# Encoder layer on eight cores: seven changes of order on the engines' queues, with the same instructions

**Profiler page.** The page is one execution under the profiler, slowest core; times in us unless marked ns, Lnnn a source line. Parts: engine busy times, 40 slices in busy tenths (PEclk is TensorE's granted clock), DMA queues, the critical chain, the costliest instruction groups (busy, mean ns, idle before and its releaser), DMA issues.

```text
span 548.7 us, 9366 instructions; the slowest of 8 cores (545.5 to 548.7 us)
## 1 busy us (share of the span) xinstructions
PE 517.9 (94%) x3762; PEld 461.0 (84%) x3762; DVE 359.3 (65%) x544; ACT 290.2 (53%) x536; POOL 196.0 (36%) x144
## 2 busy tenths in 40 slices
PE   3999899999999999999999999989999999999993
PEld 3898899999998666777677779989999999999992
DVE  3546663667665455598365179878778778778784
ACT  4677654481114554576344657564644645645554
POOL 0011320200203321000003325577677676676662
PEclk9999999999998999999999999999999999999997
DMA  8983504230202004301200286043544535546412
GB/s 226 312 248 117 147 0 145 87 93 1 78 1 99 1 2 87 72 0 47 108 0 1 78 274 226 12 182 124 222 176 171 231 136 210 190 156 229 154 40 76
DMA packets 15165, 65.29 MB, mean 119 GB/s; under 512 B 1800, under 2 KB 2568, under 8 KB 11410
## 3 DMA queue, kind: packets, MB, share of 16 engines
q1 hardware_dynamic: 15122, 64.69, 35.3%
HBM read 61.51 MB, written 1.05 MB: 114 GB/s over the span
## 4 chain that ended last, share of the span: by engine, by line
PE 76%; DVE 9%; ACT 8%; DMA 2%; issue 2%; SPq 1%; POOL 0%; ACTq 0%; DVEq 0%
PE pair L930 22%; PE pair L743 14%; PE pair L680 12%; PE pair L1000 11%; PE pair L778 5%; PE pair L901 4%; PE pair L697 4%; PE pair L788 3%; DMA sina<-in_sin_a 2%; ACT xtok L1040 1%; DVE pair L1427 1%; ACT w_hi L1026 1%; PE pair L711 1%; DVE on L1574 1%; PE pair L691 1%
## 5 line engine op out<-in xcount | busy, mean ns | idle before, releaser
L743 PE MATMUL pair<-w_hi,at_hi 128*128 128x256 f32 (+1 forms) x328 | 100.4, 306 | 10.5 <-DVE w_lo L1324 8.9
L743 PE MATMUL pair<-w_hi,at_lo 128*128 128x256 f32 (+1 forms) x328 | 97.6, 298 | 0.0
L743 PE MATMUL pair<-w_lo,at_hi 128*128 128x256 f32 (+1 forms) x328 | 97.6, 298 | 0.0
L930 PE MATMUL pair<-xn_hi,wu_hi 128*128 128x258 f32 x336 | 95.4, 284 | 2.2 <-DVE wu_lo L1522 1.5
L930 PE MATMUL pair<-xn_hi,wu_lo 128*128 128x258 f32 x336 | 95.3, 283 | 0.0
L930 PE MATMUL pair<-xn_lo,wu_hi 128*128 128x258 f32 x336 | 94.9, 282 | 0.0
L636 POOL TENSOR_TENSOR wu_lo<-wu_st,wu_hi 128x1024 fp32r<-128x1024 f32 x22 | 74.2, 3374 | 48.1 <-ACT wu_hi L1242 48.1
L743 PEld LDWEIGHTS pair<-w_hi,at_hi 128*128 128x128 f32 x328 | 62.8, 191 | 13.9 <-issue 8.5
L1526 DVE TENSOR_TENSOR wd_lo<-wd_st,wd_hi 128x1024 fp32r<-128x1024 f32 x22 | 68.6, 3117 | 2.4 <-ACT wd_hi L1246 1.8
L930 PEld LDWEIGHTS pair<-xn_hi,wu_hi 128*128 128x128 f32 x336 | 63.5, 189 | 3.9 <-DVE wu_lo L1522 1.7
L930 PEld LDWEIGHTS pair<-xn_lo,wu_hi 128*128 128x128 f32 x336 | 63.6, 189 | 0.7
(11 more groups left out here) (215 smaller groups left out, 1202.1 us busy)
## 6 DMA issues: line engine op xcount, KB each, us to landing
wu_st<-in_w_up SPq DMA_DIRECT2D x22, 1024.0 KB, 7.0
wd_st<-in_w_down SPq DMA_DIRECT2D x22, 512.0 KB, 4.8
w_st<-in_w_in SPq DMA_DIRECT2D x12, 512.0 KB, 6.0
xtok<-in_xr SPq DMA_DIRECT2D x8, 512.0 KB, 5.5
wo_st<-in_w_o SPq DMA_DIRECT2D x4, 1024.0 KB, 7.6
xst<-in_xt SPq DMA_DIRECT2D x7, 512.0 KB, 10.5
w_st<-in_w_in SPq DMA_DIRECT2D x4, 416.0 KB, 7.9
kb_hi<-krt_hi SPq DMA_DIRECT2D x2, 528.0 KB
```

The costliest lines, as they stand in the source:

```text
L743: mm = pe.matmul(dst, lhs, rhs, start=(k == 0 and m == 0), stop=(k == NK - 1 and m == 2))
L930: mm = pe.matmul(dst, lhs, rhs, start=(k == 0 and m == 0), stop=(k == NK - 1 and m == 2))
```

**Timings so far.**

- median of 3 runs: 551.41 us
- profiled execution: 550.53 us, its span 548.7 us on the slowest core (545.5 on the fastest)
- TensorE busy: 517.9 us, 94% of the span
- VectorE, ScalarE, GpSimd busy: 65%, 53%, 36%
- mean granted clock of TensorE: 0.987 to 0.997, by core
- input projection: to about 170 us
- mixer A, products of mixer B, mixer B: about 170 to 226, 226 to 257, 257 to 320 us

**Task.**

```python
hn = rmsnorm(x, g_attn);  proj = hn @ w_in
qa, ka, va, c_q, c_kv, k_rope = split(proj)          # 512, 512, 512, 256, 128, 32 columns
o_a = dilated_attention(rope(qa), rope(ka), va)      # mixer A: 8 heads x 64, three strided windows merged
qb = rmsnorm(c_q, g_q_lora) @ w_uq                   # mixer B: latent attention, 8 heads x (64 + 32)
kv = rmsnorm(c_kv, g_kv_lora) @ w_ukv                # keys 64, values 64 a head; one shared rotary key of 32
o_b = dense_attention(qb with rope, [k_nope, rope(k_rope)], v)
x = x + concat(rmsnorm(o_a), rmsnorm(o_b)) @ w_o
u = conv3(rmsnorm(x) @ w_up) + b_conv                # 2 x 2816 columns
y = rmsnorm(x + (silu(gate) * val) @ w_down)
```

**Patch.** The same instructions run on each engine; seven places of their order, or of the waits and banks, differ. The diff, with the waits in it:

```diff
-    UNITS_A += attention_units(n, ()) + {2: [("r", 0, 0)]}.get(n, [])
+    UNITS_A += attention_units(n, ()) + {1: [("r", 0, 0)], 2: [("c", 0, 0)]}.get(n, [])
...
-UNITS_A.insert(UNITS_A.index(("s", HEADS - 1, 2)) + 1, ("c", 0, 0))
...
         def unit_pair(n):
-            return pair[(0, 1, 3)[n % 3]]
+            return pair[(1, 0, 3)[n % 3]]
...
             def max_step(i, k):
                 if (i, k) == min(EARLY_A):
 
+                    pe.wait_ge(s_trev, N_ROT - 1)
+                    pe.wait_ge(s_pads, 3)
+                if EARLY_A.get((i, k)) == (0, 1):
+
                     pe.wait_ge(s_trev, N_ROT)
-                    pe.wait_ge(s_pads, 3)
...
             def attention(mx):                          # TensorE
+                    if n == 1 and mx is MixerA:
+                        pe.wait_ge(s_vev, N_V)
+                    elif n == 1:
+                        pe.wait_ge(s_bv, NT)
...
-            pe.wait_ge(s_vev, N_V)
+            pe.wait_ge(s_vev, N_V - 1)
             pe.wait_ge(s_const, 32)
             attention(MixerA)
...
             pe.wait_ge(s_bkl, 2 * HEADS)
-            pe.wait_ge(s_bv, NT)
             pe.wait_ge(s_kro[1], 48)
             attention(MixerB)
...
                 if i >= 2 and KIND[i - 2] in ROTARY:    # ScalarE, the loop over JOBS
                     evict_heads(i - 2)
+                for what, n, *ks in AFTER.get(i, ()):
+                    if what == "x":
+                        x_split(n)
+                if i + 1 < NT:
+                    row_squares(i + 1)
                 if kind in ROTARY:
...
-                if i + 1 < NT:
-                    row_squares(i + 1)
                 for what, n, *ks in AFTER.get(i, ()):
-                    if what == "x":
-                        x_split(n)
-                    else:
+                    if what == "w":
                         w_hi_split(n, *ks)
...
                         probs(mx, n)                    # ScalarE, attention
+                        if mx is MixerB and (a, b) == (1, 2):
+                            act.wait_ge(s_oss, 1)
+                            act.copy(osum[:], t_bank[:, 0:NQ]).then_inc(s_oss_out, 1)
...
             def o_a_ready(h):
-
-                if h == 0:
-                    act.wait_ge(s_oss, 1)
-                    act.copy(osum[:], t_bank[:, 0:NQ]).then_inc(s_oss_out, 1)
...
                 if KIND[i] in ROTARY:                   # VectorE, the loop over JOBS
                     rotate(i)
+                for what, n, *ks in AFTER.get(i, ()):
+                    if what == "x":
+                        x_split(n)
                 if i + 1 < NT:
                     rows_rrms(i + 1)
-                for kind, n, *ks in AFTER.get(i, ()):
-                    split[kind](n, *ks)
+                for what, n, *ks in AFTER.get(i, ()):
+                    if what == "w":
+                        w_lo_split(n, *ks)
```

More of the change, by code:

```diff
@@ L1334, in x_split @@
                 dve.tensor_tensor(at_lo[:, :, tok], xst[t % X_BUFS][:], at_hi[:, :, tok].bitcast(F32), ALU.subtract).then_inc(s_alo, 1)
-            split = dict(w=w_lo_split, x=x_split)
             def rows_rrms(t):
```

**Outcome.** The kernel now needs 1.2% less time.

The changed kernel takes 543.69 us (median of runs from 543.60 to 543.98), the kernel before in the same comparison 551.33 us: a ratio of 0.9876, 95% interval 0.9864 to 0.9889. One of the four runs of the kernel before, 565.90 us, fell in a slower state of the chip and is left out of the ratio. The ratio is an estimate of its own and not the quotient of the two medians (0.9861): the gain is 7.6 us by the medians, 6.8 by the ratio. The forecast was 544.3 us, range 541.5 to 548.0. The profiled execution of the changed kernel took 543.60 us, its slowest core 541.8 (before 550.53 and 548.7, 6.9 more).

The account below looks back on a forecast made before the run. TensorE, busy 94% of the span, was taken as the bound, so gains come only where it waits. Terms 3.5 + 0 + 0.56 + 0.59 + 0.69 + 0.97 + 0.78 = 7.1 us gave 544.3 us, range 541.5 to 548.0.

Parts of the forecast that it names:

- 1 x splits: First stage, 21 to 61 us: splitting x ahead of rotated tokens shortens rounds and removes two transpose waits; 3.5 us.
- 2 first maximum: At 121 us: the first row maximum's 0.61 us idle goes, but the wait moves two maxima on; 0 us.
- 3 mixer A's pair: At 170 us: mixer A's first score block no longer waits for the last value tile's eviction; 0.56 us.
- 4 shared transposes: 190 to 221 us: shared transposes move a head pair up, cutting the denominators' wait from 1.43 to about 0.5; net 0.59 us.
- 5 mixer B's pair: At 257 us: mixer B's first score block, on the other bank pair, skips the last value copy's wait; 0.69 us.
- 6 square sums: At 267 us: square sums copied behind the exponentials, so TensorE's 0.97 us wait for an exponential goes; 0.97 us.
- clock: Mixer A: some core still falls to 1.2 GHz, but late, costing 1.49 instead of 2.27 us; gain 0.78 us.
- In the rival: First stage: ScalarE blocks on a late x tile, delaying TensorE for landings after 24.2 us; 552 or more, chance 0.03.
- the high halves would follow each other by 4.9 us: First stage, expected sign in the changed profile: successive high halves of x about 4.9 us apart, against rounds of 5.20.
- the first rival: Mixer A: no core falls to 1.2 GHz, another 1.49 us gained, so 542.8 us; chance 0.20.
- The rival that the waits only move: Across the edited places: waits only move, VectorE behind each; 1.9 us of the sum left, 549.5 us; chance 0.10.
- the loads of x pace the first stage: Rival, first stage: x tiles must land earlier, so half the x split gain is lost; 546.0 us, chance 0.17.

Follow-up runs that it names:

- x_only: The kernel before with only the new x split order put in (split ahead of the rotated tile's copy and row squares); 547.70 us, ratio 0.9948.
- no_rc: The changed kernel with the shared key and query-rank transposes back in their old places; 544.28 us, ratio to the kernel before 0.9881.
- no_max_bankb: The changed kernel with the first row maximum's wait and mixer B's old bank pairs both restored; ratio to the kernel before 0.9881.
- no_osum: The changed kernel with the copy of the square sums back ahead of the exponentials; 544.78 us, ratio to the kernel before 0.9891.
- no_bank_a: The changed kernel with mixer A alone back on the old bank pairs; 546.37 us, ratio to the kernel before 0.9915.
- no_x: The changed kernel with x tiles again split behind the rotated tile's copy and the row squares; 546.21 us, ratio to the kernel before 0.9917.
- warm: The changed kernel with 14 products of zeros on TensorE ahead of its first own product; 543.30 us, ratio to the kernel before 0.9873.
- bank_a_only: The kernel before with mixer A alone put on the new bank pairs; 548.75 us, ratio 0.9958.

**Why the prediction was right, and where it failed.**

| step | predicted | measured | from |
|---|---|---|---|
| 1 x splits | 3.5 | 2.4 to 2.9 | table 2.44 and 2.76, ratio of x_only 2.9; medians 2.5 and 3.65 |
| 2 first maximum | 0 | 0.0 | table, 0.79 and 0.77 |
| 3 mixer A's pair | 0.56 | 0.72 | table |
| 4 shared transposes | 0.59 | 0.55 | table, no_rc |
| 5 mixer B's pair | 0.69 | 0.63 | table, no_max_bankb |
| 6 square sums | 0.97 | 1.24 | table, no_osum |
| clock | 0.78 | 1.4 to 2.0 | no_bank_a, 2.15 (ratios) or 2.68 (medians) less 0.72 |
| sum | 7.1 | 6.8 to 7.6 | ratio, medians |

In the mean of the cores the parts add up: 2.44 + 0.02 + 0.72 + 0.55 + 0.63 + 1.24 and 1.31 for the clock (54.17 - 52.31 = 1.86, less 0.55) make 6.9, and the rows of the table sum to 6.88.

The time lies 0.6 below the forecast by the medians and 0.3 above it by the ratio (0.9876 of 551.41 is 544.6). That it lies so near is luck: the two large misses, item 1 by 0.6 to 1.1 less and the clock by 0.6 to 1.2 more, nearly cancel, and items 3 and 6 were 0.4 larger together. **Item 1, "I charge 0.1 us at the start"** failed. I had the path (landing, split, squares, copy, GpSimd: 26.1) and took it as just in time from the one landing of 22.5; the runs show 3.75 us from split to transposes and, in the changed kernel, landings from 22.5 to 24.2, so on seven of its eight cores this path sets the transposes. The price is 0.7 us in the mean (no_x against changed), not 0.1. In the rival I then took the threshold from the wrong path, tile 3's low half (24.2), where the copy's path gives 22.3. The rest of the item, the round and the two transposes, was 3.17 in the mean of the cores, and on the slowest ones 95.78 (before) against 92.21 (x_only), 3.57: there the argument from the busy time of each engine held. That the high halves would follow each other by 4.9 us was wrong: ScalarE goes ahead at its own 3.9 us, and TensorE alone keeps 4.97.

**The clock, "I take it that some core still falls, but late"** failed: none fell. This was the first rival, with a chance of 0.20. Core 4 had fallen 5.1 us behind the start of its first block; the waits up to there (0.56, 0.60 and 0.29 ahead of the first, fourth and seventh block) were the same row as on the other cores, and item 3 leaves none, 0.29 and 0.16 of them. Nor do cores 1 and 4 show what the rival reads from them, that the second wait alone need not bring a fall: both had the first one too. The price of a fall, 2.27 us, was right (13.78 less 11.56 is 2.22).

Item 2 is the plainest case of a wait that moves: 0.61 gone, 1.06 new, nothing gained, as read from the one row of VectorE behind both. Item 4's wait for the denominators fell to 0.28, not 0.5, and item 6 was undersized since I took the idle row for the wait. The 0.1 us that item 5 put between ScalarE's copy and the first block, without a row, is 0.14 in the changed kernel (251.29 to 251.43). The rival that the waits only move holds for item 2 alone. That the loads of x pace the first stage came true for tile 3 alone: behind it ScalarE waits for no x tile in the changed kernel.

**What to carry to other kernels.**

Before a step that waits for a transfer is put ahead of one that is ready, compute when the ready one is needed, along its own path, and spare the first round where the transfer is latest. A short wait of TensorE costs its length and, here on some cores, a stretch at half the clock (2.2 us a fall in mixer A), and the slowest core sets the time; so waits close together are worth removing beyond their sum. An edit that removes a wait pays only if the engine that ends the next one comes earlier too.

**What was not expected.**

- The same two waits (0.56 and 0.60) on all eight cores made some fall and left others at full clock, four and four in the profile of no_bank_a; why is open. With the new pairs, where no wait ahead of these blocks is over 0.30, none of 88 fell.
- Products of zeros up to 6.7 us did not keep the clock up over 2.31 us of idle time on core 7 of warm, nor over what idle time there was on 13 more of the 16 cores.
- With the changed order TensorE runs 111 us (12.80 to 124.54) without a wait, so what a core is late at the start it stays late: the cores reach the first maximum within 1.8 us of each other (117.73 to 119.55), before within 0.9 (120.96 to 121.83). The old order does not by itself keep them together, though: in bank_a_only they lie 1.9 apart.
